# The same buffers in another order: those that matmuls read start at multiples of 2048 bytes

**Profiler page.** The page is one execution under the profiler, slowest core; times in us unless marked ns, Lnnn a source line. Parts: engine busy times, 40 slices in busy tenths (PEclk is TensorE's granted clock), DMA queues, the critical chain, the costliest instruction groups (busy, mean ns, idle before and its releaser), DMA issues.

```text
span 2190.3 us, 31232 instructions
## 1 busy us (share of the span) xinstructions
PE 2089.4 (95%) x13108; PEld 1660.8 (76%) x13108; DVE 1287.9 (59%) x1935; ACT 1040.5 (48%) x1576; POOL 127.5 (6%) x106
## 2 busy tenths in 40 slices
PE   5979989999996998999999999999999999999998
PEld 4666757777775665878788888888877778888887
DVE  3468767766637775346646766535245566766633
ACT  3546644455635664377845433324244355433322
POOL 0012213100011220000000000000000000000000
PEclk9989999999997998999999999999999999999999
DMA  9999980222326995221213222323231212323220
GB/s 397 383 365 376 383 325 1 77 104 92 117 99 251 356 358 210 87 78 39 78 39 116 82 111 83 119 75 110 80 118 62 88 66 99 114 79 115 77 106 39
DMA packets 40956, 325.89 MB, mean 149 GB/s; under 512 B 7359, under 2 KB 8511, under 8 KB 21951
## 3 DMA queue, kind: packets, MB, share of 16 engines
q1 hardware_dynamic: 28152, 290.68, 34.8%
q0 software_dynamic: 11200, 27.80, 3.7%
q10 hardware_dynamic: 1456, 5.32, 0.6%
HBM read 312.17 MB, written 24.19 MB: 154 GB/s over the span
## 4 chain that ended last, share of the span: by engine, by line
PE 89%; DVE 4%; ACT 3%; DMA 2%; issue 1%; SPq 0%; ACTq 0%; DVEq 0%; POOLq 0%
PE PS L166 83%; PE PS L999 2%; PE PS L748 1%; PE PS L1348 1%; PE PS L1119 0%; DMA work<-in_xtok 0%; DMA work<-ys 0%; DMA ring<-in_wexp 0%; DVE work L2658 0%; ACT work L1844 0%; PE PS L884 0%; DVE work L2728 0%; ACT XH L1485 0%; ACT WR L1443 0%; ACT work L1443 0%
## 5 line engine op out<-in xcount | busy, mean ns | idle before, releaser
L166 PE MATMUL PS<-HS,RS 128*128 128x512 f32 (+1 forms) x3224 | 728.2, 385 | 0.0
L166 PEld LDWEIGHTS PS<-HS,RS 128*128 128x128 f32 x3224 | 594.5, 188 | 121.1 <-issue 1.2
L2026 DVE TENSOR_TENSOR RS<-ring,RS 128x1024 fp32r<-128x1024 f32 x199 | 243.7, 1227 | 303.6 <-ACT RS L1443 303.6
L1443 ACT ACTIVATE RS<-ring 128x1024 fp32r<-128x1024 f32 x199 | 207.7, 1051 | 259.9 <-PE PS L166 259.9
L166 PE MATMUL PS<-RS,HS 128*128 128x512 f32 x1344 | 309.4, 391 | 3.1 <-DVE HS L2381 2.7
L166 PEld LDWEIGHTS PS<-RS,HS 128*128 128x128 f32 x1344 | 252.6, 189 | 56.7 <-issue 2.4
L1957 ACT ACTIVATE work<-work,vec 128x512 f32<-128x512 f32 x88 | 71.8, 816 | 240.0 <-DVE work L2796 240.0
L2026 DVE TENSOR_TENSOR CR<-ring,WR 128x1024 fp32r<-128x1024 f32 x128 | 153.2, 1221 | 36.9 <-ACT WR L1443 33.9
L1443 ACT ACTIVATE WR<-ring 128x1024 fp32r<-128x1024 f32 x140 | 146.6, 1056 | 52.1 <-PE PS L166 46.4
L166 PE MATMUL PS<-work 128*64 128x128 f32 (+5 forms) x1728 | 133.2, 296 | 23.3 <-DVE work L2085 19.8
L1443 ACT ACTIVATE work<-PS 128x384 f32<-128x384 f32 (+2 forms) x198 | 89.1, 486 | 115.6 <-PE PS L781 37.4
(11 more groups left out here) (314 smaller groups left out, 2843.2 us busy)
## 6 DMA issues: line engine op xcount, KB each, us to landing
ring<-in_wexp SPq DMA_DIRECT2D x32, 2048.0 KB, 10.7
ring<-in_wmod SPq DMA_DIRECT2D x24, 2048.0 KB, 11.2
ring<-in_ffnu SPq DMA_DIRECT2D x22, 2048.0 KB, 7.7
ring<-in_wexp SPq DMA_DIRECT2D x32, 1024.0 KB, 11.0
ring<-in_ffnd SPq DMA_DIRECT2D x10, 2048.0 KB, 7.2
ring<-in_dilqk SPq DMA_DIRECT2D x5, 2048.0 KB, 7.7
ring<-in_sbqk SPq DMA_DIRECT2D x4, 2048.0 KB, 7.8
ring<-in_dilv SPq DMA_DIRECT2D x3, 2048.0 KB, 7.7
```

The costliest lines, as they stand in the source:

```text
L166: return T.matmul(out, l, r, start=start, stop=stop, skip_group_check=True)
L1443: return S.activation(out, x, ACT.Copy, **kw)
L2026: V.tensor_tensor(lo, src, hi.bitcast(F32), ALU.subtract).then_inc(w_lo, 1)
```

**Starting point.**

- time, median of 3 runs: 2193.46 us (2191.18 to 2195.58)
- span of the profiled execution: 2190.3 us
- PE busy: 2089.4 us (95%), 13108 matmuls
- PEld busy: 1660.8 us (76%)
- DVE busy: 1287.9 us (59%)
- ACT busy: 1040.5 us (48%)
- HBM read: 312.17 MB, 154 GB/s over the span

**Computes.**

```python
a = jnp.einsum('nd,edf->nef', hf, w_gate)          # experts, layers 0 and 1
b = jnp.einsum('nd,edf->nef', hf, w_up)
hid = jax.nn.silu(a) * b * gates.astype(h.dtype)[..., None]
return jnp.einsum('nef,efd->nd', hid, w_down).reshape(shp)
...
qkv = xn @ w_qkv                                    # second block
...
h = xn @ w_up                                       # conv_ffn, 1024 -> 5632
h = lax.conv_general_dilated(h, conv_w[:, None, :], window_strides=(1,),
                             padding=[(CONV_W - 1, 0)], ...) + conv_b
g, u = h[..., :D_FF], h[..., D_FF:]
return (jax.nn.silu(g) * u) @ w_down                # 2816 -> 1024
```

**Modification.** The calls that place the buffers stand in another order. The small buffers come first; then the top is rounded up to a multiple of 2048 bytes (18432), and XL, ring, sq, work and XH follow at 18432, 34816, 108544, 116736 and 180224, each a multiple of 2048. sc, adrow, rs, rst and the two blocks of constants, cst and vec, come last. Sizes, names, views and every instruction stay as they were, but for the addresses.

```diff
--- before.py
+++ after.py
@@ -105,26 +105,27 @@
     def sb(name, n, dt=F32):
         return place(name, [128, n], dt)
 
-    cst, vec = sb("cst", NCST), sb("vec", NVEC)
-    XL = place("XL", [128, 8, 512], F32)
-    XH = sb("XH", 8448)
-    XC, HB = XH[:, 0:2048].rearrange("p (c n) -> p c n", n=256), XH[:, 2048:8448]
-    cells = sb("ring", CELL * CELLS)
     mod = place("mod", [128, 2, 48, 2], F32)
     aff = place("aff", [128, 2, 2, 8, 2], F32)
     plv = place("plv", [128, 8, 2], F32)
-    sc = place("sc", [128, 8, 32], F32)
-    adrow = place("adrow", [128, 2, 128], F32)
-    sq = place("sq", [128, 4, 512], F32)
-    tiny = sb("tiny", 8)
-    rs = place("rs", [128, 2, 128], F32)
-    rst = place("rst", [128, 4, 4], F32)
     identb = sb("identb", 128, BF16)
     negm = sb("negm", 128, BF16)
     blk = place("blk", [128, 32], I32)
     slots = place("slots", [128, 16, 2], I32)
+    tiny = sb("tiny", 8)
+    top[0] += -top[0] % 2048
+    XL = place("XL", [128, 8, 512], F32)
+    cells = sb("ring", CELL * CELLS)
+    sq = place("sq", [128, 4, 512], F32)
     NW = 15872
     work = sb("work", NW)
+    XH = sb("XH", 8448)
+    XC, HB = XH[:, 0:2048].rearrange("p (c n) -> p c n", n=256), XH[:, 2048:8448]
+    sc = place("sc", [128, 8, 32], F32)
+    adrow = place("adrow", [128, 2, 128], F32)
+    rs = place("rs", [128, 2, 128], F32)
+    rst = place("rst", [128, 4, 4], F32)
+    cst, vec = sb("cst", NCST), sb("vec", NVEC)
 
     HS = place("HS", [128, 8, 2, 512], F32R, where["XH"])
     XHR = place("XHR", [128, 2048], F32R, where["XH"])
```

**Forecast.** The prediction took TensorE to bound the kernel, with 89% of the chain. Its terms, 0 for the matmuls and about -1 us for loading, led to a forecast of no change: 2192 us, range 2174 to 2206.

**Effect.** Run time stayed within half a per cent, down by 0.34%.

The changed kernel takes 2185.97 us (median of 20 runs, 2179.89 to 2189.55) where the kernel before takes 2192.3 us (20 runs). The ratio is 0.9966, with a 95% interval from 0.9959 to 0.9973: faster by 0.34%, about 7.5 us; the two medians are 6.3 us apart.

What follows compares the result with a forecast made beforehand.

Steps and rivals of the forecast that it cites:

- likeliest case: Whole kernel: no change, 2192 us, time within 0.2% of before; chance 0.44.
- That TensorE bounds the kernel and no work is removed: Whole kernel: TensorE holds 89% of the chain, DVE 4%; the change removes no instruction, wait or byte, only moves operands.
- That the matmuls gain nothing: TensorE matmuls: 0.232 us a step in an expert, 0.227 us with RS and HS alone, no better buffer seen; term 0.
- That up to 60 us could be won if the start address itself cost time: Large RS and HS matmuls (3224 and 1344): at most 0.014 us each, about 60 us; nothing expected of it.
- That equal starts would collide: RS and HS matmuls: operands at the same place within 2048 bytes slow them to 0.232 us; 23 us more, 2216 us.
- That loading gains about 1 us: Loaded stretches, first 340 us and second expert group: aligned transfers a per cent faster on some 100 us, about -1 us.
- The range and the chances: Whole kernel: 2174 to 2206 us; faster by over 0.2% 0.31, within 0.2% 0.44, slower by over 0.2% 0.25.

**Why the prediction was wrong in its likeliest case.**

**The main cause.** The kernel became faster because neighbouring fp32r matmuls on TensorE now read operands whose buffers start at the same remainder by 256 bytes. Before, the remainders were 224 for the two large activation buffers and the weight ring, 32 for sq (the buffer of squares, used for activations too) and 128 for work (the large work buffer); matmuls that mix them started one after the other every 231 to 233 ns, and after the change every 227 to 228 ns. Summed over 6712 steps between neighbouring matmuls that is 6.6 us, of 7.5 us measured by the ratio (6.3 us by the medians). With the old order of the buffers kept and only two paddings put in, which brought sq and work to the remainder of the others, the kernel took 2185.64 us (0.9963 of before); with the new order and work displaced by 64 bytes from the others it took 2191.88 us (1.0003); by 256 bytes, 2183.45 us (0.9956).

**That TensorE bounds the kernel and no work is removed: right.** The chain is 89% TensorE in both profiles, and the instructions are the same.

**That the matmuls gain nothing: wrong, and this is the step that failed.** The prediction had the two numbers in hand, 0.232 us a step in an expert, where operands from three buffers alternate, and 0.227 us in products of RS and HS alone. It asked which single buffer lies better, found none, and took the difference for nothing. The question was about buffers that are read together: RS (a view of the ring) and HS (a view of the activation buffer XH) were the fast case with both at 224 by 256, although neither started at a multiple of 256. Some 1440 steps among mixed remainders fell by 3.4 to 6 ns each, 6.3 us together; the term stood at 0. The prediction also said that the 0.232 us held whichever pair is read, but its rows give only the mean over 22 steps: single steps in that expert, behind its first ones, repeat 225, 235, 232, 237, 236 and 228 ns, and lie between 226 and 228 ns after the change.

**That up to 60 us could be won if the start address itself cost time: did not come.** That bound was put on the matmuls of RS and HS, from which the prediction expected nothing, and they stayed at 226.9 ns, with both buffers at remainder 0 as with both at 224. What keeps them above the 213 ns of 512 columns at 2.4 GHz was not tried.

**That equal starts would collide: the wrong sign.** The feared case was that operands at the same place within 2048 bytes get in each other's way, for 23 us more. The matmuls of RS and HS did not slow down (226.9 ns before and after), and equal remainders by 256 bytes are the fast case.

**That loading gains about 1 us: not shown.** The rates in the loaded stretches are the same within some per cent (397 and 404, 383 and 379 GB/s in the first slices). The stages that wait for transfers differ by 1 to 5 us from profile to profile in both directions, more than the term. The prediction also took the loaded stretches for faster than its row has them: the slice rates are 325 GB/s in the sixth slice and 251 to 358 GB/s around the second group of experts, where it said 365 to 397.

**The range and the chances.** 2186 us lies inside the range of 2174 to 2206 us, but that is luck and the width of the range, not the mechanism: the sum behind the forecast had nothing for the matmuls that gained. The largest chance, 0.44, was on no change, and 0.31 on what happened.

**What to carry to other kernels.**

Where matmuls follow each other without a gap, compare the steps from start to start of groups that read different buffers; two groups of one shape with different steps at the same granted clock are a lead, not noise. In this kernel it was enough to place every buffer that the fp32r matmuls read at the same remainder by 256 bytes, which took 608 bytes of padding in the old order (448 ahead of sq and 160 ahead of work), and no multiple of 2048 was needed. That 256 bytes are the measure was tried with the work buffer alone. The gain is small, 3 to 6 ns in 231 to 233 and only on matmuls that mix buffers: check first how much of the time such matmuls make up.

**What the runs showed of the hardware that was not expected.**

- The step depends on the operands of close matmuls together, by 256 bytes. With work displaced by 0, 64, 128, 256 and 384 bytes from the others, the experts' steps are 228.0, 232.4, 231.1, 228.0 and 231.1 ns. In a long run of RS and HS matmuls the load of the next weights begins 3 ns after a matmul's start and takes 188 ns, so one reads beside the other, but which reads meet is not shown.
- It reaches further than the two matmuls of a step. In the query projection of the kernel before, 42 steps lie between matmuls that both read only the ring and XH, both at remainder 224, with a matmul that reads work on either side. They took 234.6 ns, and 227.9 ns after the change.
- On the weight load, the Trainium skill, "SBUF — State Buffer", in the section on the bandwidth-pool intuition, gives TensorE a second independent read port for LDWEIGHTS. No run here sees ports. The steps nevertheless depend on how the operands lie to each other, by 3.4 ns a matmul in the experts.
- The Trainium skill, "SBUF — State Buffer", in its specifications for TRN2, gives cachelines of 16 bytes, with a penalty each time an access goes on to a new line. All starts here are multiples of 32 and so begin a line in every layout; by that alone the layouts would be alike. The measurement decides: displacing work by 64 bytes took the whole gain (ratio 1.0003).
- It is not the other engines. In the kernel before, 25 steps of the attention projections fell in moments in which ACT, DVE and GpSimd were all idle, and they averaged 233.3 ns; after the change 17 such steps average 226.6 ns. Nor is it the transfers: none ran from 408 to 412 us in the kernel before, where the steps took 233 ns.
- Even with equal remainders the first matmuls behind a break are slow. In an expert of the changed kernel nine steps took 0.232 us each and the 13 behind them 0.227. The matmuls of RS and HS alone show it too: the first nine steps of their runs average 229.8 ns before and 230.0 after, the later ones 226.7 in both. What ends this was not tried. It is why the experts stay at 228.0 ns on average.
- In the attention's scores and their product with the values (425 to 640 us), the changed kernel and its four variants, all with XH behind work, are 0.6 to 1.5 us shorter than the kernel before, and the old order with padding is 0.1 us shorter. This belongs to other, small matmuls; its cause stays open, and the full gain was there without it.
